# One transformer trunk step on eight cores: other buffers and another order for the late weight loads

## What was changed

The list of units, the homes of the small units, the turn of the late buffers, what a late buffer waits for, and the layout of the attention's temporaries are changed; the arithmetic is the same.

- The temporaries that are dead at the cache copy-out (constants, `cqf`, `ckvf`, `ckv_hi`, `ckv_lo`, `krr`, `rt`, the cached inputs, `cq_sq`: 6144 floats in each partition) are laid out first. Under them lie `late` 0 to 2, which now wait for the cache copy-out's transposes and the last rotation; `late` 3 to 6 wait as before.
- `in1` 4 and 6 share one `raw` buffer, `uk` 0, 1 and `uv` 0, 1 another (`SHARED`). So `uq` 0 and 1 come into buffers that are free earlier.
- The high and low parts of `uk` and `uv` share one place of the ring, the former home of `in1` 3, and all four may be split once this unit was used; ScalarE makes three of the splits behind the mask copies. `in1` 2 is loaded and split ahead of `in1` 4.
- `far` 0 waits for the last adaLN load's use instead of `in1` 3's; `out1` 1, 2 and 3 go to the `raw` buffers of `in1` 3, `in1` 2 and of `uk` and `uv`; the late turn follows the order in which buffers become free. The `part` buffers under `in1` 2's place wait for `in1` 2 (its last product, `vc`) instead of `uv` 1.
- The cache and constant loads are issued ahead of `out1` 2 instead of ahead of `uv` 0.

```diff
+SHARED = ({("in1", 4): 0, ("in1", 6): DT * 32}, {("uk", 0): 0, ("uk", 1): 512, ("uv", 0): 1024, ("uv", 1): 1536})
...
     add("in1", 1, DT, 256, 3)
+    add("in1", 1, DT, 256, 2)
     add("in1", 1, DT, 32, 4)
-    add("in1", 1, DT, 256, 2)
...
+        small_home = {}
+        for n, name in enumerate(SHARED[1]):
+            home = (w_hi, w_lo)[n // 2][ring_place[split_index[number[("in1", 3)]]]]
+            s = split_index[number[name]]
+            small_home[s] = tuple(home[:, 1024 * (n % 2) + 512 * x:1024 * (n % 2) + 512 * x + 512] for x in range(2))
+            former[s] = split_index[number[("in1", 3)]]
...
-                oldest = [(near + b) % RAW for b in range(RAW)]
-                turn_of = [*range(RAW, first_of_w), *oldest[:4], *range(first_of_w, first_late), *oldest[4:],
-                           *range(first_late, len(buffers))]
+                in_3, in_2, in_4, for_uk, for_uq = (buffer_of[number[name]] for name in (("in1", 3), ("in1", 2), ("in1", 4),
+                                                                                 ("uk", 0), ("uq", 0)))
+                later = ring_place[split_index[number[("in1", 2)]]]
+                turn_of = [RAW, in_3, in_2, for_uk, in_4, *range(RAW + 1, first_of_w), first_of_w + later,
+                           first_of_w + SPLIT + later, for_uq, buffer_of[number[("uq", 1)]], first_of_w + 1 - later,
+                           first_of_w + SPLIT + 1 - later, *range(first_late, len(buffers))]
...
-                if (name, i) == ("uv", 0):
+                if (name, i) == ("out1", 2):
                     dense.filled(sp, ("down", 0, DT - 1))
                     for to, src in cache:
...
+                    elif u == first_far:
+                        sp.wait_ge(S["vada_used"], VADA)
                     elif u >= first_far and buffer_of[u] < first_late:
-                        sp.wait_ge(*release[number[("in1", 3) if buffer_of[u] < first_of_w else ("uv", 1)]])
+                        sp.wait_ge(*release[number[("in1", 2) if (buffer_of[u] - first_of_w) % SPLIT == later else ("uv", 1)]])
+                    elif u >= first_far and buffer_of[u] < first_late + 3:
+                        misc.filled(sp, ("ctx_cache",))
+                        sp.wait_ge(S["roped"], 4)
...
-                split_to(split_index[number[("in1", 2)]] + 1)
+                split_to(split_index[number[("in1", 4)]] + 1)
...
             act.activation(mask_r[:, 1, :], cst("mla_mask"), ACT.Copy).then_inc(S["masks_ready"], 1)
+            split_unit("uv", 1)
...
-            split_unit("uk", 1)
...
-            split_unit("uv", 0)
...
-            split_unit("uv", 1)
```

More of the change, by code:

```diff
@@ L466, in build @@
         release = {}
+        ring_units = [s for s, u in enumerate(split_units) if units[u][:2] not in SEAM_UNITS and units[u][0] not in ("uk", "uv")]
+        ring_place = {s: n % SPLIT for n, s in enumerate(ring_units)}
+        former = {s: ring_units[n - SPLIT] for n, s in enumerate(ring_units) if n >= SPLIT}
+        small_home = {}
[4 more added lines that the diff above has]
+            former[s] = split_index[number[("in1", 3)]]
         buffers = [t[:, :] for t in raw] + [t[:, :] for t in far] + [t[:, :] for t in of_w + late]
@@ L472, in build @@
         early = [number[name] for name in EARLY_UNITS]
+        shared_by = {number[name]: [number[other] for other in group] for group in SHARED for name in group}
+        offset = {number[name]: at for group in SHARED for name, at in group.items()}
         buffer_of, near = [], 0
@@ L476, in build @@
                 buffer_of.append(RAW + 1 + early.index(u))
+            elif u in shared_by and u != shared_by[u][0]:
+                buffer_of.append(buffer_of[shared_by[u][0]])
             elif u < first_far:
@@ L481, in build, with whole_raw @@
                 first_of_w, first_late = RAW + len(far), RAW + len(far) + len(of_w)
-                oldest = [(near + b) % RAW for b in range(RAW)]
-                turn_of = [*range(RAW, first_of_w), *oldest[:4], *range(first_of_w, first_late), *oldest[4:],
-                           *range(first_late, len(buffers))]
+                in_3, in_2, in_4, for_uk, for_uq = (buffer_of[number[name]] for name in (("in1", 3), ("in1", 2), ("in1", 4),
[4 more added lines that the diff above has]
+                           first_of_w + SPLIT + 1 - later, *range(first_late, len(buffers))]
                 buffer_of.append(turn_of[(u - first_far) % len(turn_of)])
-        previous = [max((v for v in range(u) if buffer_of[v] == buffer_of[u]), default=None) for u in range(len(units))]
+        previous = [max((v for v in range(u) if buffer_of[v] == buffer_of[u] and v not in shared_by.get(u, ())), default=None)
+                    for u in range(len(units))]
         def loaded(u):
             n, k = units[u][2] * units[u][3], units[u][2]
-            return buffers[buffer_of[u]][:, 0:n].rearrange("p (k n) -> p k n", k=k)
+            return buffers[buffer_of[u]][:, offset.get(u, 0):offset.get(u, 0) + n].rearrange("p (k n) -> p k n", k=k)
+        def whole_raw(u, at=0, to=None):
+            n = units[u][2] * units[u][3] if to is None else to
+            return buffers[buffer_of[u]][:, offset.get(u, 0) + at:offset.get(u, 0) + n]
         raw_need, seen = [], [0] * len(buffers)
@@ L498, in build @@
             raw_need.append(seen[buffer_of[u]])
+        for u, group in shared_by.items():
+            raw_need[u] = raw_need[group[-1]]
         vada_in = [sem("vada_in0"), sem("vada_in1")]
@@ L523, in build @@
         assert max(columns_at_up) < FT and max(columns_at_down) < DT
-        ring_units = [s for s, u in enumerate(split_units) if units[u][:2] not in SEAM_UNITS]
-        ring_place = {s: n % SPLIT for n, s in enumerate(ring_units)}
-        former = {s: ring_units[n - SPLIT] for n, s in enumerate(ring_units) if n >= SPLIT}
         def high(s):
+            if s in small_home:
+                return small_home[s][0]
             return w_hi[ring_place[s]] if s in ring_place else kr_hi if split_units[s] == number[("in1", 4)] else x_hi
         def low_part(s):
+            if s in small_home:
+                return small_home[s][1]
             return w_lo[ring_place[s]] if s in ring_place else kr_lo if split_units[s] == number[("in1", 4)] else x_lo
@@ L1235, in _ @@
                         sp.wait_ge(S["odd_sent"], 64)
-                elif native[last]:
-                    sp.wait_ge(*release[last])
-                else:
-                    for done, need in lows[split_index[last]][-1]:
-                        sp.wait_ge(done, need)
+                else:
+                    for v in shared_by.get(last, [last]):
+                        if native[v]:
+                            sp.wait_ge(*release[v])
+                        else:
+                            for done, need in lows[split_index[v]][-1]:
+                                sp.wait_ge(done, need)
                 dst = loaded(u)
```

23 lines of the change are left out of this document (12 added, 11 removed).

## The program it belongs to

```python
def odd_project(h, w_in, q_norm_g, w_uq, kv_norm_g):
    qc, kc, vc, cq, ckv, kr = split_cols(h @ w_in, ODD_SPLITS)
    qm = (rms_norm(cq, q_norm_g) @ w_uq).reshape(B, T, H_D, NOPE + ROPE)
    return qc, kc, vc, qm, rms_norm(ckv, kv_norm_g), kr

def mla_kv(ckv, kr, w_uk, w_uv):
    k_nope = (ckv @ w_uk).reshape(B, T, H_D, NOPE)
    ...
    return k, (ckv @ w_uv).reshape(B, T, H_D, VD)

def odd_mixer_latent(...):
    oc = attend_window_with_context(...)     # 8 query heads, cached keys and values
    od = attend_dense(...)                   # 8 heads over the compressed keys and values
    return concatenate([oc, od]) @ w_out
...
x = x + g1 * out
h = rms_norm(x, norm2_g) * (1.0 + sc2) + sh2
x = x + g2 * swiglu(h, ffn_w1, ffn_w3, ffn_w2)
```

## Baseline

| | us |
|---|---|
| median of the runs shown | 681.35 (680.86 to 689.81, 3 runs) |
| the profiled execution, its own time | 682.14 |
| its span, slowest core (4) | 680.3 |
| spans of the eight cores | 669.6 to 680.3 |
| TensorE busy | 571.4 (84%) |
| VectorE, GpSimd, ScalarE busy | 412.6 (61%), 257.9 (38%), 229.2 (34%) |
| DMA | 164.02 MB, mean 241 GB/s |

### Its profile

The page is one execution under the profiler, slowest core; times in us unless marked ns, Lnnn a source line. Parts: engine busy times, 40 slices in busy tenths (PEclk is TensorE's granted clock), DMA queues, the critical chain, the costliest instruction groups (busy, mean ns, idle before and its releaser), DMA issues. The chain is left out here.

```text
span 680.3 us, 11007 instructions; the slowest of 8 cores (669.6 to 680.3 us)
## 1 busy us (share of the span) xinstructions
PE 571.4 (84%) x4432; PEld 471.4 (69%) x4432; DVE 412.6 (61%) x703; ACT 229.2 (34%) x381; POOL 257.9 (38%) x188
## 2 busy tenths in 40 slices
PE   1559999699998897987989698988979999899562
PEld 0228888599886696986978698888978763565220
DVE  0556889999726868587888887578439353200001
ACT  0027324332456642533333334332454443210100
POOL 0002848668864238243335435456673110000000
PEclk9968999799999999999889989998998999899997
DMA  7999787368469599999979976598873599999990
GB/s 214 306 279 289 236 265 233 101 213 263 151 158 308 164 296 284 233 264 280 269 196 290 283 253 189 140 280 257 234 214 131 134 330 310 300 314 309 324 330 20
DMA packets 136704, 164.02 MB, mean 241 GB/s; under 512 B 6151, under 2 KB 105294, under 8 KB 136398
## 3 DMA queue, kind: packets, MB, share of 16 engines
q1 hardware_dynamic: 125552, 136.78, 67.8%
q10 hardware_dynamic: 11102, 26.54, 12.5%
HBM read 161.70 MB, written 1.61 MB: 240 GB/s over the span
## 5 line engine op out<-in xcount | busy, mean ns | idle before, releaser
L553 POOL TENSOR_TENSOR w<-raw,w 128x512 fp32r<-128x512 f32 x167 | 243.5, 1483 | 285.6 <-ACT w L1328 285.5
L566 PE MATMUL banks<-h_hi,w 128*128 128x256 f32 (+1 forms) x600 | 178.8, 298 | 21.3 <-POOL w L553 8.1
L567 PE MATMUL banks<-h_lo,w 128*128 128x256 f32 (+1 forms) x600 | 173.2, 289 | 0.0
L568 PE MATMUL banks<-h_hi,w 128*128 128x256 f32 (+1 forms) x600 | 173.1, 289 | 0.0
L566 PEld LDWEIGHTS banks<-h_hi,w 128*128 128x128 f32 (+1 forms) x600 | 117.9, 197 | 32.3 <-issue 16.0
L1328 ACT ACTIVATE w<-raw 128x2048 fp32r<-128x2048 f32 (+2 forms) x66 | 111.0, 1681 | 71.1 <-PE banks L568 59.7
L567 PEld LDWEIGHTS banks<-h_lo,w 128*128 128x128 f32 (+1 forms) x600 | 118.1, 197 | 0.2
L568 PEld LDWEIGHTS banks<-h_hi,w 128*128 128x128 f32 (+1 forms) x600 | 117.8, 196 | 0.2
L553 DVE TENSOR_TENSOR w<-raw,w 128x512 fp32r<-128x512 f32 (+1 forms) x66 | 60.4, 950 | 16.9 <-ACT w L1328 16.3
L566 PE MATMUL banks<-u_hi,w 128*128 128x256 f32 x176 | 50.8, 289 | 5.0 <-DVE w L553 5.0
L691 PE MATMUL banks<-raw,cond 128*32 128x256 f32 x448 | 35.7, 446 | 22.5 <-DMA raw<-in_ada_w 22.5
(11 more groups left out here) (388 smaller groups left out, 935.5 us busy)
## 6 DMA issues: line engine op xcount, KB each, us to landing
raw<-in_ada_w SPq DMA_DIRECT2D x28, 1024.0 KB, 9.7
raw<-in_ffn_w SPq DMA_DIRECT2D x44, 512.0 KB, 9.2
vada_raw<-in_ada_w ACTq DMA_DIRECT2D x20, 1024.0 KB, 9.6
raw<-in_w_in_even SPq DMA_DIRECT2D x18, 1024.0 KB, 10.0
raw<-in_ffn_w SPq DMA_DIRECT2D x12, 1024.0 KB, 18.6
raw<-in_ffn_w SPq DMA_DIRECT2D x16, 704.0 KB, 9.4
late<-in_ffn_w SPq DMA_DIRECT2D x9, 1024.0 KB, 18.7
part<-in_ffn_w SPq DMA_DIRECT2D x8, 1024.0 KB, 19.7
```

The lines of the kernel that those rows point to most:

```text
L553: eng.tensor_tensor(low_part(s)[:, at:to], buffers[buffer_of[u]][:, at:to], high(s)[:, at:to].bitcast(F32), ALU.subtract).then_inc(S[done], 1)
L566: pe.matmul(out, s_hi, m_hi, start=first and j == 0, stop=False)
L567: pe.matmul(out, s_hi, m_lo, start=False, stop=False)
L568: mm = pe.matmul(out, s_lo, m_hi, start=False, stop=last and j == len(terms) - 1)
```

## Timing with the edit

Run time went down by 1.4%.

| | before | changed |
|---|---|---|
| median (lowest to highest), us | 682.64 (680.86 to 689.81, 4 runs) | 670.75 (665.85 to 674.05, 4 runs) |
| ratio | | 0.9861, 95% interval 0.9826 to 0.9896 |
| profiled execution, span of its slowest core | 682.14, 680.3 (core 4) | 674.05, 672.3 (core 0) |
| mean span of the eight cores there | 675.0 | 662.8 |

The changed kernel is 1.4% faster, inside the 2% that a measurement here takes for no change, and inside the forecast range; the forecast centre was 667.7. On the third and the fourth TensorE's granted clock was lower on a part of the cores in most executions, so there only the cores at 0.925 and more (on the third its second die) are compared, by their mean span.

A forecast was written before the change was run, and what follows sets the result against it. The prediction took the stream of the last feed-forward weights in SyncE's queue as the bound. out1 3 landing 14.8 us earlier, less 1.1 of dry spells, gave 13.7: profiled 668.4, median 667.7, range 662.5 to 677.5.

The forecast's parts named there:

- What bounds it: At the end, the stream of 33 feed-forward weight loads in SyncE's queue, 111.9 us at 3.39 each; TensorE not the bound.
- When out1 3 is let go: SyncE's wait for the low part of uv 1: 533.1 + 0.4 + 0.5 = 534.0 us.
- the 0.4 of the moved split: The 32-column unit's split on ScalarE, now between the large split and the norm's root, starts the attention 0.4 us later.
- When it lands: out1 3, issued into an empty queue, lands 5.1 us later, at 539.1 instead of 553.9: 14.8 earlier.
- The cache copies: Moved behind other loads in the queue, they land at 523.2 us against TensorE's 522.7: a stall of 0.5, bounds 0 and 3.
- The queue's head as a rival: Cache copies land 3 to 8 us late, moving the attention and the stream's restart: 671 to 676; chance 0.17.
- the case for slower: Constants landing late delay mask copies, small splits and later weight loads; 20 us late gives 687; chance 0.07.
- Dry spells: Stream fed in batches runs dry before late 3: 1.1 us taken, bounds 0 and 3.
- The half-width term: Four output-projection pieces of 64 partitions take 10.9 us for 2 MiB; as fast as full loads, 4 us earlier.
- The size: Gain 14.8 - 1.1 = 13.7 us: profiled execution 682.1 to 668.4, median 667.7, 2.0% less.

The follow-up runs named there:

- the third and the fourth: Third and fourth chip, of the second and third groups of experiments; on the fourth, mean spans 669.4 us for the kernel before, 657.7 for the changed kernel.
- second chip: Chip of the first group of experiments; the changed kernel, run again unchanged against the kernel before: 668.89 against 679.10 us, ratio 0.9872.
- late 0 to 2 alone: Kernel before with reordered temporaries and late 0 to 2 freed at the cache copy-out, nothing else of the change; ratio to before 1.0023.
- first profiles: Profiled executions of the kernel before and the changed kernel in the result table's runs: 682.14 and 674.05 us.
- the old places: Changed kernel with the splits of uk 1, uv 0 and uv 1 back behind vc and between the keys' evacuations: 683.11 us, ratio to before 1.0063.
- the run at full width: Kernel before with out1 0 and 1 each loaded in one piece of 128 partitions instead of two of 64: mean span 669.7 us against 670.7.
- half of the columns: Changed kernel with most of down1's products on half of the output columns: mean span 658.2 us against the changed kernel's 657.7 (fourth chip).

## Looking back

### Why the prediction came out as it did

- *What bounds it.* In the kernel before the stream, as predicted: with `out1` 3's landing 14.0 to 14.4 earlier the end comes 11.6 (second chip, against late 0 to 2 alone) to 13.7 (first profiles) earlier from the start of the layer. In the changed kernel TensorE is as much the bound as the stream: on seven of eight cores of the first profile it waited at most 0.2 us for loads in `down1`, on the fourth chip 1.0 to 3.7.
- *A misread row, and with it a step that failed.* The prediction set TensorE aside as a bound. "It went through its first 16 loads in 15.66 us, about 1 us each" is wrong: x128 is 8 loads of 16 products, 1.96 us each. TensorE's 33 loads take some 65 to 70 us from 77 to 79 behind the start (592.31 to 659.85 on core 0, where it hardly waits): it ends some 145 behind it, just where the stream lets it now (last landing 142). What it waited for loads there in the kernel before (core 4, 587 to 672; us in all, times, longest):

```profile
PE banks L608 <- DMA raw<-in_ffn_w: 7.5, 5, 1.9
PE banks L608 <- DMA part<-in_ffn_w: 4.2, 4, 1.4
...
PE banks L608 <- DMA far<-in_ffn_w: 1.2, 2, 0.7
PE banks L608 <- DMA late<-in_ffn_w: 1.0, 2, 0.5
```

  Together 13.9 us, and that is about all that an earlier stream could give while the attention ends where it did. The forecast gain of 13.7 lies just under a bound that it had not counted. At a clock of 0.91 the bound was reached (0.8 to 0.9 lost, core 4 of the first profile 3.6), and little is left for a further gain.
- *When out1 3 is let go.* Predicted 25.2 from the start (534.0 - 508.8), or 24.8 without the 0.4 of the moved split, which lies ahead of the instruction counted from; measured 24.7 on core 0; with the old places it is 39.3. The three splits and their low parts (1.66 and 3.92) are the working's 0.6 + 3 x 1.3.
- *When it lands.* 5.1 after the issue was predicted, 5.7 measured on the mean core, 6.4 on core 0.
- *The cache copies.* 0.5 us of stall were predicted, with 0 to 3 as bounds: TensorE waited at most 0.55 on a core of the first profile, 1.05 in the second, and not at all on core 0. The queue's head as a rival falls. The constants landed 5.5 us ahead of the first mask copy (527.95 against 533.48; 2.9 to 6.8 over the cores of both profiles), more than the 1.4 that were worked out, so the case for slower falls too.
- *Dry spells.* 1.1 predicted. From `out1` 3's landing to the last landing pass 111.4 after against 111.5 in the first profiles, 111.7 against 110.2 on the second chip: 0 to 1.5. Late 3 is the place: its landing comes 4.0 behind the one before, against 2.9 to 3.3 in kernels whose queue is full there.
- *The half-width term.* The pieces run at 220 GB/s after and at 215 to 223 before (539 to 547), as the rule of the Trainium skill (SBUF — State Buffer, section Door 1: The DMA port swizzle) has it, 218. But the prediction took them to cost 4 us more than full loads (a bound of its stall); the run at full width shows some 2.5 at `out1` 3's landing and 1 at the end. The gain itself was forecast from the measured landing, so this did not enter it: 3.6 MiB at the prediction's 3.3 us per MiB and these 2.5 make some 14 (an estimate), as measured.
- *The size.* From the start the profiled execution was forecast to take 157.8 (668.4 less 1.8, less 508.8) and took 157.9. That it agrees so well is luck in part: `out1` 3 landed at 31.0 and not 30.3, the 33 loads took 111.0 and not 113.0, and 15.9 and not 14.5 lie behind the last landing, as TensorE was the bound there. The median lies 3 above the forecast, for which the runs suggest another reason. Of the 13.7 forecast the cores' mean gains 12.3 us (672.7 to 660.4, second chip) and the slowest of eight only 10 (677.7 to 667.8). In each of the profiled executions on the first two chips the slowest core is the one that began the second layer last, and that start varies by 7 to 15 us over the cores of one execution (first and second chip). Whether the change widens this spread is not settled; it was not tried.

### What to carry to other kernels

When weights stream to the end, what a change is worth is the bytes that it takes out of the stream, but only if the queue's head restarts no later and every buffer behind it comes free in time: here early loads, early splits and early releases paid together (some 10 us); without the early splits nothing was left, without the early releases 1.6, and the early releases alone paid nothing. The early loads or the early splits alone were not run. Before pricing an earlier stream, find the next bound in the same stretch: count what one load gives each engine (products per load, not rows of a timeline), and how long the engine waits for loads there, as an earlier stream gives back no more than that while the work ahead stays where it is. In a kernel on eight cores, look at the mean core and at the slowest one apart: the metric here followed the core that was late before the changed part began.

### What the hardware showed that was not expected

The granted clock of the same instructions differs by execution. TensorE's order up to 500 us is the same in both kernels, yet in the window from 60 to 120 it was granted 1.00 in the profile before, 0.91 after, 0.90 in the run with late 0 to 2 alone, and 1.00 again in the changed kernel on the fourth chip (columns as in the earlier trace rows; before, after):

```profile
60.00:120.00 60.00, 58.36 (x441) 50.83 (x439) 50.14 (x76) 25.45 (x30) 41.35 (x32) 1.00 0.82 255
```
```profile
60.00:120.00 60.00, 59.37 (x421) 51.56 (x420) 47.20 (x73) 23.76 (x28) 42.87 (x32) 0.91 0.75 240
```

In the last stretch of after (644 to 658 on core 0, TensorE busy without a pause) it read 0.82, between the levels of 1.2 and 2.4 GHz, where before it was 1.00. The Trainium skill (TensorE: Matmul & The Clock Gate, section Seeing it yourself) says that a limit on current holds a die at 13/16, 81.2%, while several of its cores run dense products; the number agrees, and no run here varied how many cores are busy.

Relief can be taken back by the clock. With half of the columns TensorE's eight products of one load first took 1.03 to 1.15 us, and then, when it stood waiting between loads, 2.04 at a granted 0.50, which is the level of 1.2 GHz; the full products took 2.00 at 1.00. TensorE's timeline and windows, core 7:

```profile
631.05 1.15 PE L639 MATMUL banks<-raw,X 128*64 128x256 f32 x8 [1.30 <-DMA raw<-in_ffn_w]
634.17 2.04 PE L639 MATMUL banks<-part,X 128*64 128x256 f32 x8 [1.97 <-DMA part<-in_ffn_w]
```
```profile
629.00:634.00 5.00, 1.90 (x16) 0.91 (x12) 0.00 (x0) 0.00 (x0) 0.00 (x0) 0.89 0.97 331
634.00:639.00 5.00, 3.75 (x16) 1.96 (x16) 0.00 (x0) 0.00 (x0) 0.00 (x0) 0.50 0.99 318
```

So here less work on a waiting engine ended no sooner behind the last load: 1.6 to 2.9 us, 2.4 on the mean core, where the full products took 2.05 on seven of eight cores.
